# One layer of a hybrid state-space and convolution decoder: prologue work moved between engines, entry LayerNorm issued ahead of its transposes

## The edit

The DG loop is moved, unchanged, ahead of everything that ScalarE does for winsc. The loop that makes CP0 and CSF is moved from VectorE to GpSimd, with temporaries of its own. KB is made after the winsc loop instead of before it. The entry of a subtile is split in two: entry_A (load, statistics, scaling) and entry_B (transposes and evacuation), and entry_A runs two subtiles ahead; the power on GpSimd becomes a square root on ScalarE and a reciprocal on VectorE.

```diff
     e_ar = ts(AI2t[:, :, 1], PW[:, 8, 1, :], -1.0, ALU.mult)
+    DG = K.sb("DG", [128, 2, 31, 128], BF16)
+    for c in range(8):                      # moved here from behind the WP/WT loop
...
+    POOL.wait(e_ar, e_z)
+    pput_pad(lambda sl, gm: CP0[sl, :, 0, gm, :], CRE)
+    pput_pad(lambda sl, gm: CP0[sl, :, 1, gm, :], CIM, negate=True)
     for tp in range(8):
         pr, pi = PW[:, tp + 1, 0, :], PW[:, tp + 1, 1, :]
-        tt(TA[:], CRE[:], bq(pr), ALU.mult)
-        tt(TB[:], CIM[:], bq(pi), ALU.mult)
-        tt(TA[:], TA[:], TB[:], ALU.subtract)
-        put_pad(lambda sl, gm: CSF[sl, :, tp, 0, gm, :], TA)
...
+        ptt(TCp[:], CRE[:], bq(pr), ALU.mult)      # POOL.raw.tensor_tensor, then POOL.wait on it
+        ptt(TDp[:], CIM[:], bq(pi), ALU.mult)
+        ptt(TCp[:], TCp[:], TDp[:], ALU.subtract)
+        pput_pad(lambda sl, gm: CSF[sl, :, tp, 0, gm, :], TCp)
...
-    PE.wait(e_cs, e_id)                     # KB: matmuls and evacuation
-    for j in range(8):
...
     e_wz = POOL.mark(POOL.raw.memset(WP[:], 0.0))
     DVE.wait(e_wz)
     for s in range(8):                      # WP, transposes, WT, store to winsc: unchanged
...
+    PE.wait(e_cs, e_id)                     # KB moved here
+    for j in range(8):
...
-    def emit_entry_sub(ti_, st, guard_ev):
+    def entry_A(ti_, st):
...
-        POOL.wait(e)
-        e = POOL.mark(POOL.raw.tensor_tensor(out=RS[0:R, sl, 1:2], in0=RS[0:R, sl, 0:1], in1=NHALF[0:R, :],
-                                             op=ALU.pow))
+        ACT.wait(e)
+        e = ACT.mark(ACT.raw.activation(out=RS[0:R, sl, 1:2], in_=RS[0:R, sl, 0:1], func=AF.Sqrt))
+        DVE.wait(e)
+        e = DVE.mark(DVE.raw.reciprocal(out=RS[0:R, sl, 1:2], in_=RS[0:R, sl, 1:2]))
         DVE.wait(e)
         e_n = DVE.mark(DVE.raw.tensor_scalar(out=XS[0:R, sl, :], ...))
+        return dict(sl=sl, e_n=e_n)
+
+    def entry_B(ti_, st, A_, guard_ev):
...
+        nA = {}
+        if ti + 1 < len(tiles):
+            for m_ in range(min(2, len(subts[ti + 1]))):
+                nA[m_] = entry_A(ti + 1, subts[ti + 1][m_])
         for st in subt:
...
-                    emit_entry_sub(ti + 1, subts[ti + 1][nxt_i], e_t)
+                    entry_B(ti + 1, subts[ti + 1][nxt_i], nA[nxt_i], e_t)
+                    if nxt_i + 2 < len(subts[ti + 1]):
+                        nA[nxt_i + 2] = entry_A(ti + 1, subts[ti + 1][nxt_i + 2])
```

More of the change, by code:

```diff
@@ L393, in build @@
     e_ar = ts(AI2t[:, :, 1], PW[:, 8, 1, :], -1.0, ALU.mult)
+    DG = K.sb("DG", [128, 2, 31, 128], BF16)
+    dg_free = [None, None]
+    dg_sem = [DmaSem(K, "dg0"), DmaSem(K, "dg1")]
+    for c in range(8):
+        slot = c % 2
+        eng = ACT
+        eng.wait(dg_free[slot], e_id, ev_pl)
+        for jt in range(31):
+            col = V("conv_w") + jt * 8 + c
+            ins = ACT.raw.activation(out=DG[:, slot, jt, :], in_=IDB[:], func=AF.Identity,
+                                     scale=VECS[:, col:col + 1])
+        e_dg = eng.mark(ins)
+        SP.wait(e_dg)
+        dg_free[slot] = dg_sem[slot].add(nc.sync.dma_start(out=dsc[c], in_=DG[:, slot, :, :].rearrange("p t m -> p (t m)")))
+    ev_dsc = [dg_free[0], dg_free[1]]
     def bq(ap2d):
@@ L429, in build, with pp, ptt, pput_pad @@
     put_pad(lambda sl, gm: BBP[sl, :, 1, gm, :], BBI)
-    put_pad(lambda sl, gm: CP0[sl, :, 0, gm, :], CRE)
-    put_pad(lambda sl, gm: CP0[sl, :, 1, gm, :], CIM, negate=True)
+    TCp = K.sb("TCp", [128, 32, 16], F32)
+    TDp = K.sb("TDp", [128, 32, 16], F32)
+    def pp(ins):
+        e = POOL.mark(ins)
+        POOL.wait(e)
+        return e
+    def ptt(out, a_, b_, op):
+        return pp(POOL.raw.tensor_tensor(out=out, in0=a_, in1=b_, op=op))
+    def pput_pad(dst_fn, src, negate=False):
+        last = None
+        for gm in range(2):
+            sl = slice(64 * gm, 64 * gm + 64)
+            if negate:
+                last = POOL.raw.tensor_scalar(out=dst_fn(sl, gm), in0=src[sl], scalar1=-1.0, scalar2=None,
+                                              op0=ALU.mult)
+            else:
+                last = POOL.raw.tensor_copy(out=dst_fn(sl, gm), in_=src[sl])
+        return pp(last)
+    POOL.wait(e_ar, e_z)
+    pput_pad(lambda sl, gm: CP0[sl, :, 0, gm, :], CRE)
+    pput_pad(lambda sl, gm: CP0[sl, :, 1, gm, :], CIM, negate=True)
     for tp in range(8):
         pr, pi = PW[:, tp + 1, 0, :], PW[:, tp + 1, 1, :]
-        tt(TA[:], CRE[:], bq(pr), ALU.mult)
-        tt(TB[:], CIM[:], bq(pi), ALU.mult)
-        tt(TA[:], TA[:], TB[:], ALU.subtract)
-        put_pad(lambda sl, gm: CSF[sl, :, tp, 0, gm, :], TA)
[L439 to L442, removed]
+        ptt(TCp[:], CRE[:], bq(pr), ALU.mult)
+        ptt(TDp[:], CIM[:], bq(pi), ALU.mult)
+        ptt(TCp[:], TCp[:], TDp[:], ALU.subtract)
+        pput_pad(lambda sl, gm: CSF[sl, :, tp, 0, gm, :], TCp)
+        ptt(TCp[:], CRE[:], bq(pi), ALU.mult)
+        ptt(TDp[:], CIM[:], bq(pr), ALU.mult)
+        ptt(TCp[:], TCp[:], TDp[:], ALU.add)
+        e_cs = pput_pad(lambda sl, gm: CSF[sl, :, tp, 1, gm, :], TCp, negate=True)
     SP.wait(e_cs)
@@ L445, in build @@
     ev_cssc = cs_sem.add(nc.sync.dma_start(out=cssc, in_=CSF[:].rearrange("p q t r g c -> p (q t r g c)")))
-    PE.wait(e_cs, e_id)
-    kb_evs = []
-    for j in range(8):
[L450 to L481, removed]
     WP = K.sb("WP", [128, 2, 32, 2, 16], BF16)
@@ L528, in build @@
     ev_winsc0 = wt_free[0]
[L530 to L543, removed]
@@ L544, in build @@
-    ev_dsc = [dg_free[0], dg_free[1]]
+    PE.wait(e_cs, e_id)
+    kb_evs = []
+    for j in range(8):
+        b = BK.alloc() if j % 2 == 0 else b
+        base = (j % 2) * 256
+        for qq in range(4):
+            q = 4 * j + qq
+            osl = PS[32 * qq:32 * qq + 32, b, base:base + 256]
+            first = (j % 2 == 0)
+            for ri in range(2):
+                K.MM(osl[:, 0:32], lhsT=BBP[:, q, ri, :, :].rearrange("p g c -> p (g c)"),
+                                 rhs=CP0[:, q, ri, :, :].rearrange("p g c -> p (g c)"),
+                                 start=(first and ri == 0), stop=False, skip_group_check=True,
+                                 tile_position=(0, 32 * qq))
+            for ri in range(2):
+                ins = K.MM(osl[:, 32:256].rearrange("p (t m) -> p t m", m=32),
+                                       lhsT=BBP[:, q, ri, :, :].rearrange("p g c -> p (g c)"),
+                                       rhs=CSF[:, q, 0:7, ri, :, :].rearrange("p t g c -> p t (g c)"),
+                                       start=False, stop=(ri == 1), skip_group_check=True,
+                                       tile_position=(0, 32 * qq))
+        if j % 2 == 1:
+            e_mm = PE.mark(ins)
+            DVE.wait(e_mm)
+            for jj in (j - 1, j):
+                bs = (jj % 2) * 256
+                for qq in range(4):
+                    last = DVE.raw.tensor_copy(
+                        out=KB[32 * qq:32 * qq + 32, jj, :, 32 * qq:32 * qq + 32],
+                        in_=PS[32 * qq:32 * qq + 32, b, bs:bs + 256].rearrange("p (t m) -> p t m", m=32))
+            e_kb = dv(last)
+            BK.release(b, e_kb)
@@ L546, in build @@
+    for j in range(8):
+        last = DVE.raw.scalar_tensor_tensor(out=KB[:, j, 0, :], in0=IDF[:], scalar=V("ssm_d", j),
+                                            in1=KB[:, j, 0, :], op0=ALU.mult, op1=ALU.add)
+    e_kbd = dv(last)
     if "prologue" in dbg:
@@ L734, in main_loop @@
     subts = [make_subt(T) for T in tiles]
-    def emit_entry_sub(ti_, st, guard_ev):
-        XB = B0
-        entry_evs = entry_evs_by_tile.setdefault(ti_, [])
+    def entry_A(ti_, st):
         c0, R = st["c0"], st["R"]
@@ L758, in emit_entry_sub @@
                                              scalar2=RS[0:R, sl, 1:2], op0=ALU.subtract, op1=ALU.mult))
+        return dict(sl=sl, e_n=e_n)
+    def entry_B(ti_, st, A_, guard_ev):
+        XB = B0
+        entry_evs = entry_evs_by_tile.setdefault(ti_, [])
+        c0, R = st["c0"], st["R"]
+        sl, e_n = A_["sl"], A_["e_n"]
         PE.wait(e_n, pev["ident"])
@@ L795, in main_loop @@
     issue_win(None, True)
-    for st0 in subts[0]:
-        emit_entry_sub(0, st0, None)
+    _A = {}
+    for m0, st0 in enumerate(subts[0]):
+        if m0 < 2:
+            _A[m0] = entry_A(0, st0)
+    for m0, st0 in enumerate(subts[0]):
+        entry_B(0, st0, _A[m0], None)
+        if m0 + 2 < len(subts[0]):
+            _A[m0 + 2] = entry_A(0, subts[0][m0 + 2])
     chk("start", 0)
```

## The program it belongs to

```python
xp = layer_norm(concat([meta, x_prompt]), ln_in_g, ln_in_b)    # entry LayerNorm; 16 meta rows
xs = layer_norm(x_sample, ln_in_g, ln_in_b)
# one layer, D = 1024, D_FF = 4096
proj = x @ w_in + b_in                        # u | GLU pair | gate_a | gate_b
y = s5_scan(u, ...)                           # diagonal complex SSM, 64 groups of 16 channels, state 64
z = gelu(y);  pa = (z * sigmoid(z @ w_glu + b_glu)) @ w_a_out
glu = cg[..., :W] * sigmoid(cg[..., W:])
cv = silu(layer_norm(depthwise_conv31(glu) + conv_b))
pb = cv @ w_b_out + b_b_out
x = layer_norm(ALPHA * x + (sigmoid(gate_a) * pa + sigmoid(gate_b) * pb) @ w_o + b_o)
x = layer_norm(ALPHA * x + relu(x @ w_ff1 + b_ff1)**2 @ w_ff2 + b_ff2)
```

## The kernel as it stood

| what | value |
|---|---|
| median of 2 runs | 2805.09 us (2788.34 to 2821.85) |
| the profiled execution | 2787.9 us, span 2786.9 us (cores 2769.9 to 2786.9) |
| mean granted TensorE clock of a core | 0.779 to 0.851 |
| busy: PE, DVE, ACT, POOL | 1711.0, 682.9, 711.9, 579.2 us |

### Profiler output for the unedited kernel

One profiled execution on the slowest core, in us unless ns is written; L12 is line 12 of the kernel. 1 busy time (PEld: TensorE's weight loads), 2 busy tenths in 40 slices (PEclk: granted clock), 3 DMA queues, 4 the chain that ended last, 5 costly groups with the idle time before them and its releaser, 6 DMA issues.

```text
span 2786.9 us, 37690 instructions; the slowest of 8 cores (2769.9 to 2786.9 us)
## 1 busy us (share of the span) xinstructions
PE 1711.0 (61%) x14298; PEld 978.1 (35%) x14298; DVE 682.9 (25%) x1237; ACT 711.9 (26%) x1318; POOL 579.2 (21%) x1323
## 2 busy tenths in 40 slices
PE   0010000797969458895963889879179796943755
PEld 0010000443624243372432436334144462423654
DVE  4870001203130420214033121321410322040121
ACT  0000075213141321313232132233221314131332
POOL 6000000272012007400310570022027202203001
PEclk9955555798689769968986897889579878975868
DMA  9999944442324215323432431524234242429736
GB/s 114 117 138 112 110 120 142 158 149 91 121 78 150 75 62 193 113 77 113 136 91 87 154 119 62 166 91 136 71 126 144 81 137 83 139 61 192 234 118 202
DMA packets 233775, 338.80 MB, mean 122 GB/s; under 512 B 29807, under 2 KB 213295, under 8 KB 231645
## 3 DMA queue, kind: packets, MB, share of 16 engines
q1 hardware_dynamic: 209261, 299.75, 33.6%
q0 software_dynamic: 24336, 36.64, 13.2%
HBM read 346.37 MB, written 63.73 MB: 147 GB/s over the span
## 4 chain that ended last, share of the span: by engine, by line
PE 55%; DVE 14%; DMA 11%; another core or an unknown queue 7%; ACT 7%; issue 4%; POOL 1%; SPq 1%; DVEq 0%; ACTq 0%; POOLq 0%
PE PS L112 53%; DMA XS<-xp 3%; ACT DG L539 3%; DMA WSL<-wsc_aout 2%; DMA WSL<-wsc_in 2%; PE PS L116 2%; DVE TMPA L1070 2%; DVE TA L327 1%; DMA WSL<-wsc_ff 1%; ACT B L1273 1%; DVE R L1257 1%; DVE R L1260 1%; DVE B L780 1%; DMA WSL<-dsc 1%
## 5 line engine op out<-in xcount | busy, mean ns | idle before, releaser
L112 PE MATMUL PS<-B,WSL 128*128 128x512 bf16 (+1 forms) x4160 | 841.2, 368 | 279.9 <-ACT R L1276 108.8
L112 PEld LDWEIGHTS PS<-B,WSL 128*128 128x128 bf16 x4160 | 401.9, 104 | 714.9 <-issue 356.3
L1292 POOL TENSOR_TENSOR G<-G 128x512 bf16<-128x512 bf16 (+1 forms) x160 | 146.6, 916 | 1032.8 <-ACT G L1288 1031.3
L112 PE MATMUL PS<-G,WSL 128*128 128x512 bf16 (+2 forms) x1528 | 269.8, 335 | 31.1 <-POOL G L1292 18.4
L112 PE MATMUL PS<-GLU,WSL 128*128 128x512 bf16 (+1 forms) x1240 | 240.8, 339 | 0.2 <-issue 0.2
L116 PE MATMUL PS<-IDF,XS 128*128 128x128 f32 (+1 forms) x144 | 34.0, 415 | 312.8 <-DVE XS L757 312.8
L112 PEld LDWEIGHTS PS<-G,WSL 128*128 128x128 bf16 x1528 | 143.7, 101 | 156.5 <-issue 38.3
L1288 ACT ACTIVATE G<-PS,VECS 128x512 bf16<-128x512 f32 (+1 forms) x160 | 100.4, 628 | 298.3 <-PE PS L112 295.8
L1304 DVE TENSOR_TENSOR R<-PS,R 128x512 f32<-128x512 f32 (+1 forms) x80 | 49.2, 615 | 493.6 <-PE PS L112 493.5
L112 PEld LDWEIGHTS PS<-GLU,WSL 128*128 128x128 bf16 x1240 | 119.3, 97 | 118.7 <-issue 0.6
L112 PE MATMUL PS<-B,KB 128*128 128x64 bf16 (+1 forms) x1440 | 150.4, 276 | 15.2 <-DVE HB L1134 12.7
(11 more groups left out here) (161 smaller groups left out, 1647.6 us busy)
## 6 DMA issues: line engine op xcount, KB each, us to landing
WSL<-wsc_ff SPq DMA_DIRECT2D x80, 1024.0 KB, 5.7
WSL<-wsc_in SPq DMA_DIRECT2D x50, 1024.0 KB, 5.7
WSL<-dsc SPq DMA_DIRECT2D x40, 992.0 KB, 5.4
SSMW<-winsc SPq DMA_DIRECT2D x5, 4096.0 KB, 16.8
SSMW<-cssc SPq DMA_DIRECT2D x5, 4096.0 KB, 15.8
wsc_ff<-w_ff POOLq DMA_DIRECT2D x4, 4096.0 KB, 297.4
wsc_in<-w_in POOLq DMA_DIRECT2D x5, 2048.0 KB, 64.4
WSL<-wsc_bout SPq DMA_DIRECT2D x10, 1024.0 KB, 5.7
```

Of the source, the lines that this page charges most:

```text
L112: return self.nc.tensor.matmul(*a, **kw)
L1292: e2 = POOL.mark(POOL.raw.tensor_tensor(out=HDN[:, ol, :], in0=HDN[:, ol, :], in1=HDN[:, ol, :], op=ALU.mult))
```

## Expected

It took the prologue as bound by DMA engines, then ScalarE, and transitions by the order of work. 2788 - 50 - 75 - 5 - 6 = 2652 us, plus 13 us allowed, gave 2665 us, range 2625 to 2715 us.

## Measured

The edit saved 5.9% of the run time.

| | before | after |
|---|---|---|
| median of all runs | 2796.74 us (10 runs) | 2634.49 us (11 runs) |
| ratio after/before | | 0.9407, 95% interval 0.9371 to 0.9443 |
| span of the profiled execution, core 7 | 2786.9 us | 2631.0 us |
| busy on it: PE, DVE, ACT, POOL | 1711.0, 682.9, 711.9, 579.2 us | 1706.8, 640.0, 713.1, 661.8 us |

A forecast was written before the change was run, and what follows sets the result against it.

The forecast's parts named there:

- 50 for the prologue: Prologue: 80 us of exposed tail removed, conversion ends 26 us later, less a few for the crowded end: 50 us saved.
- 75 for three full transitions: Between tiles: 6 to 7 us saved on each of four subtiles, 25 us in each of three transitions.
- 5 for the last one: Last transition between tiles: perhaps 5 us saved.
- 6 for the first entry: First entry: two subtiles prepared ahead save 6 us.
- 13 us were put back: Whole kernel: 13 us allowed for a TensorE clock below 0.78 of full speed and weight loads as new waits.
- a load of 4.3 us stands in each round of 13.9 us: Between tiles: a subtile's round lasts 13.93 us between YS copies, 4.33 us of it input load; order of work binds.
- The even round of 7 us: Between tiles: with two subtiles prepared ahead only VectorE's own work remains, about 7 us a round.
- the square root's table is already resident there: Entry between tiles: Sqrt is already resident on ScalarE; no separate saving was given.
- 26 had been worked out: Prologue: 7.9 MB of stores moved early share full DMA engines at 3.3 us per MB, so conversion ends 26 us later.
- less a few for the crowded end: Prologue: a few us taken off the 54 us saving for the crowded end, leaving 50.
- the loop delays the winsc loop and that this is hidden: Prologue: the GpSimd output-matrix loop delays the winsc loop from 147 us to 150 to 200 us, hidden behind conversion.
- present 0.78: TensorE: granted clock of the kernel before, as a share of full speed; fewer pauses may lower it.

The follow-up runs named there:

- the split runs: Follow-up runs with parts of the change alone or one part altered, against the kernel before; prologue alone measured ratio 0.9842, the DG move alone 0.9809.

## Looking back

### Why the prediction was right, and where its terms were off

The prediction was a sum of four savings off 2788 us: 50 for the prologue, 75 for three full transitions, 5 for the last one and 6 for the first entry, which gave 2652 us, then 13 us were put back for the clock and for new waits: 2665 us. The measured median is 2634.5 us. The main cause of the gain is the entry, split and run two subtiles ahead: with it alone the kernel took 0.957 of its time, with the prologue's changes alone 0.984, together 0.941. Most of it lies in the three full transitions, each from the reciprocal of a tile's last LayerNorm to the next tile's first matmul: 77.4 us became 49.3 us. Unless another core is named, stretches are those of core 7, the slowest before and after.

**Transitions: right mechanism, a little short.** It was said that the order of the work binds there, that a load of 4.3 us stands in each round of 13.9 us, and that each transition would give 25 us. It gave 28.1 us. With only the loads moved ahead a transition took 56 us, so three quarters of the gain are load latency and a quarter is the statistics out of TensorE's way. The even round of 7 us did not come: it is about 9 us for the first two subtiles, since VectorE, in program order, waits for the load of the third and of the fourth subtile before it makes the next YS copy, and 3.2 us for the last two, which are prepared already.

**The square root in place of the power: nothing between full tiles, about 9 us at the last one.** The prediction gave no separate term to it. Its remark that the square root's table is already resident there held for 17 of the 18 square roots of core 7; the first, in the first entry, had a table load of 1.28 us in front of it. With the power left on GpSimd under the lookahead the full transitions stayed at 49 to 51 us, but the stretch from the last reciprocal to the end took 307.9 us (mean of the cores) and not 298.3 us.

**The last transition: the term that was mis-sized most.** It was put at "perhaps 5" us, without a reason; the stretch from the last reciprocal to the end became 24.0 us shorter (27.7 us on the mean of the cores). The order of SyncE's queue is the first reason. Chain of waits after, 2328 to 2400 us:

```profile
2360.73 6.16 DMA yp<-YS
...
2377.68 17.24 DMA WSL<-wsc_in
...
2395.15 4.88 PE PS L112 x44
```

The tile's state loads go into the buffer that the last YS store has to leave, and its next weight loads stand behind them in the same queue, so these loads start only when the entry is through. The weights of the tile's first two projection units are there already; the matmuls at 2395.15 us are those of the third. The last store began 47.8 us after the reciprocal before and 32.0 us after it now; that is 15.8 us. The rest of the way to the third unit went from 44.3 to 34.4 us, another 9.9 us.

The second reason is GpSimd's program order. It issues four loads of convolution history for this tile. Before, they stood behind the last power of the entry; now nothing of the entry is in front of them. GpSimd before, 2450 to 2550 us, then after, 2250 to 2340 us:

```profile
2501.26 0.54 POOL L754 TENSOR_TENSOR RS<-RS,NHALF 16x1 f32<-16x1 f32 x1 [11.86 <-DVE RS L751]
2501.79 5.62 POOL L835 DMA_DIRECT2D G<-sconv_fm  x3
...
2323.55 5.18 POOL L870 DMA_DIRECT2D G<-sconv_fm  x3 [30.16 <-PE PS L112]
```

The first of them went out 41.2 us after the reciprocal, among the last stores; now it goes out 5.2 us before it. With the power back on GpSimd it went out 23.7 us after it, and the third unit began 70.6 us after the reciprocal and not 61.4 us (means of the cores; before the change 86.9 us). So some 9 us of this stretch come with the power's move off GpSimd. That the history loads crowd the last stores and the state loads fits: the last store but one took 8.20 us to land with them beside it, and 2.65 us without (the slowest core of each run). No run moved these loads alone.

**The prologue: 38.9 us and not 50.** Two parts of the term were right. The whole DG tail left the chain, and the conversion's end moved from 366.1 to 393.1 us, 27 us, where 26 had been worked out from 7.9 MB at 3.3 us per MB. The chip used for the split runs shows 24 to 26 us: the crowded waits end at 361.2 us with DG late and at 385.0 to 386.8 us with DG early, whatever was done to the output matrices. That it is the DG stores' bytes which move it was not tested by leaving them out. What failed is "less a few for the crowded end": behind the conversion stood KB, 17 us of VectorE that the old order hid, and the prediction had not named it. With KB put back ahead of the winsc loop the prologue ended at 397.3 us and not at 406.1 us. Placed last, it needs PSUM banks that the evacuations of WT hold until the stores have landed, and so it can't start before the conversion is over. That is 9 of the missing 11 us.

**The move of CP0 and CSF to GpSimd: no gain, as said.** The prediction held that the loop delays the winsc loop and that this is hidden. With only the DG loop moved, and everything else on its old engine, the prologue ended at 397.2 us, as early as with the GpSimd loop and KB in its old place (397.3 us). The loop itself is slower there. Groups of the kernel after, 0 to 480 us:

```profile
L463 POOL TENSOR_SCALAR CSF<-TCp 64x512 bf16<-64x512 f32 x16 | 23.7, 1484 | 1.8 <-POOL TCp L456 1.3
L456 POOL TENSOR_TENSOR TCp<-TCp,TDp 128x512 f32<-128x512 f32 x16 | 20.2, 1261 | 2.3
L456 POOL TENSOR_TENSOR TDp<-CIM,PW 128x512 f32<-128x512 f32 x16 | 16.9, 1056 | 2.3
L466 POOL CAST CSF<-TCp 64x512 bf16<-64x512 f32 x16 | 9.7, 608 | 1.4
```

The same operations took 692, 692, 421 and 422 ns on VectorE. The Trainium skill (GPSIMD Engine Reference, 4.1 Engine selection) tells the reader to keep elementwise work on VectorE, with GpSimd about twice as slow for two inputs and roughly at line rate for one. For two inputs the trace comes near, at 1.5 to 1.8 times; for one input it does not: 608 ns against 421 ns for the cast and 1484 ns against 422 ns for the negation.

**The clock: no effect.** The prediction kept 13 us for a lower clock of a TensorE with fewer pauses. The tiles took 1723.8 us before and 1724.0 us after, at the same granted clock (0.86 to 0.88), and the prologue's changes alone left them at 1721.2 us. The "present 0.78" that the prediction started from is a mean over the whole span and not the clock of the tiles. The 33 us between the forecast and the profiled execution (2632.1 us) are these 13 us, the 19 us of the last transition, the 9 us of the full ones and 3 us of the first entry, less the 11 us of the prologue. That the forecast came this near is partly luck: the prologue was put too high, the other terms too low.

### What to carry to other kernels

When a resource in the background (here the conversion on full DMA engines) sets the end of a stage, put every piece of engine work before that end, and check the order for pieces that need a buffer which the background holds: the piece put last lies bare. Where a subtile's load, statistics, transposes and store are written one after the other, issue the loads at least one round earlier; it gave three quarters of the entry's gain in a transition. Look for the queue in which the next stage's loads stand behind this stage's last store: here the 15.8 us saved in front of that store were passed on. And before a tiny operation is put on an engine, look at what that engine issues behind it: the power cost nothing in the chain of a full transition, and 9 us where GpSimd had loads to issue behind it.

### What the runs showed of the hardware

The granted clock of a profile is no measurement before its first record. In the kernel before, cores 7 and 2 have mean clocks of 0.784 and 0.851 and spans of 2786.9 and 2772.9 us; on cores 1 and 3, of one die, they are 0.779 and 0.849 at 2785.8 and 2782.7 us. The windows show where they differ. The columns are: the window, its length, busy us and instructions of PE, PEld, DVE, ACT and POOL, the granted clock, the DMA share and GB/s. First core 7, then core 2, for the first entry:

```profile
453.00:504.00 51.00, 7.76 (x32) 6.28 (x32) 19.79 (x51) 11.68 (x32) 2.18 (x4) 0.50 0.60 185
...
453.00:504.00 51.00, 9.69 (x37) 7.17 (x39) 20.20 (x52) 11.61 (x32) 2.19 (x4) 1.00 0.56 175
```

One core is said to have 0.50 (1.2 GHz), the other 1.00 (2.4 GHz); from 150 to 366 us it is the same, with 128 matmuls busy for 14.9 us on either. In the first tile both have 0.88. TensorE's transposes of that entry on core 7, then on core 2, and some at the last entry of the kernel after, where 1.00 is recorded:

```profile
475.00 1.94 PE L116 MATMUL PS<-IDF,XS 128*128 128x128 f32 x8 [152.52 <-DVE XS L757]
...
472.13 1.94 PE L116 MATMUL PS<-IDF,XS 128*128 128x128 f32 x8 [146.41 <-DVE XS L757]
...
2351.63 1.04 PE L116 MATMUL PS<-IDF,R 128*128 128x128 f32 x8
```

Eight transposes take 1.94 us on both cores, and 1.04 us where 1.00 is recorded. So core 2 ran at the slower level too. The first clock record in its trace is at 505.1 us (core 7's is at 131.8 us), and the profile prints 1.00 for all that lies before it. All cores of the kernel after have their first record at 397 us or later; that is why their mean is 0.85 to 0.87 and not 0.78, and no time is gained by it: the tiles have 0.86 to 0.88 in both kernels. Compare clocks in stretches with dense TensorE work, and check them by the duration of one instruction. The Trainium skill (TensorE: Matmul & The Clock Gate, Part 1) calls the slower level the idle default; the 1.94 us of core 2, after 146 us without TensorE work, agree with it.

A store's time to land depends on its company far more than on its size: in the kernel after, winsc stores of 512 KB took up to 168 us to land while the conversion ran, and 3.5 to 5.0 us after it; a DG store of 992 KB took 3.8 us on free engines in the kernel before. The Trainium skill (DMA: Bandwidth & Descriptors, Queues, rings and completion order) says that each DMA engine takes turns between the queues with work, one packet at a time; that would fit, but no run here isolates it.
